# Order of loads, sums of squares and first projections at the head of a decoder block on 8 cores

**Profile.** How to read it: one execution, slowest core, us unless ns; L and a number is a source line. 1 busy time by engine, 2 the same in 40 slices (tenths; PEclk the granted TensorE clock), 3 DMA queues, 4 the chain that set the end, 5 groups by cost and what they waited for, 6 DMA issues and landing times.

```text
span 1872.6 us, 26106 instructions; the slowest of 8 cores (1865.4 to 1872.6 us)
## 1 busy us (share of the span) xinstructions
PE 1821.0 (97%) x9526; PEld 939.3 (50%) x9526; DVE 645.7 (34%) x1000; ACT 354.0 (19%) x598; POOL 532.2 (28%) x562
## 2 busy tenths in 40 slices
PE   4999999999999999999999999999999999999996
PEld 3888556544444444444444444444444444444665
DVE  6522355422222221234213321322232132224677
ACT  5323002111111113320000000000000000026555
POOL 1577512111211124441221122012112211247332
PEclk9999999999999999999999999999999999999998
DMA  9644545433344339776345433634543454331413
GB/s 245 119 82 71 94 70 97 91 72 68 68 85 92 72 70 194 153 119 119 56 89 90 66 72 68 102 57 72 98 68 72 76 90 68 68 68 19 84 68 113
DMA packets 60364, 165.80 MB, mean 89 GB/s; under 512 B 8912, under 2 KB 23376, under 8 KB 60240
## 3 DMA queue, kind: packets, MB, share of 16 engines
q0 software_dynamic: 36720, 133.71, 41.9%
q1 hardware_dynamic: 23520, 30.42, 5.3%
HBM read 285.14 MB, written 8.39 MB: 157 GB/s over the span
## 4 chain that ended last, share of the span: by engine, by line
PE 88%; SPq 7%; DMA 2%; DVE 2%; issue 1%; ACT 0%; DVEq 0%; POOLq 0%; ACTq 0%
PE bank L394 58%; PE bank L598 16%; PE bank L579 6%; PE bank L647 5%; SPq L1354 5%; PE bank L427 2%; SPq L1348 2%; DMA big<-wflat 1%; DMA big<-x_ph 1%; DVE big L1295 1%; DMA big<-big 0%; DVE big L1300 0%; ACT big L1048 0%; DVE big L1314 0%; SPq L1338 0%
## 5 line engine op out<-in xcount | busy, mean ns | idle before, releaser
L394 PE MATMUL bank<-big 128*128 128x512 bf16 (+6 forms) x6308 | 1249.4, 358 | 18.5 <-DMA big<-wflat 9.3
L394 PEld LDWEIGHTS bank<-big 128*128 128x128 bf16 (+1 forms) x6308 | 622.2, 99 | 623.0 <-issue 26.5
L598 PE MATMUL bank<-big 128*128 128x512 bf16 x1408 | 318.3, 379 | 1.3 <-DVE big L1254 1.3
L703 POOL DMA_DIRECT2D big<-wflat x253 | 139.0, 555 | 360.5 <-PE bank L394 306.5
L819 POOL TENSOR_TENSOR big<-big 128x512 f32<-128x512 f32 x88 | 111.2, 1263 | 446.8 <-ACT big L1002 446.8
L598 PEld LDWEIGHTS bank<-big 128*128 128x128 bf16 x1408 | 137.7, 98 | 167.6 <-issue 1.7
L1002 ACT ACTIVATE big<-big 128x512 f32<-128x512 f32 x88 | 55.4, 629 | 785.7 <-DVE big L1267 785.7
L1279 DVE TENSOR_TENSOR big<-big,bank 128x512 f32<-128x512 f32 x192 | 132.0, 688 | 168.7 <-PE bank L394 168.6
L1270 DVE TENSOR_TENSOR big<-bank,big 128x512 bf16<-128x512 f32 x88 | 60.9, 692 | 243.1 <-PE bank L394 232.6
L1267 DVE TENSOR_TENSOR big<-bank,big 128x512 f32<-128x512 f32 x88 | 60.9, 692 | 233.3 <-PE bank L598 233.1
L647 PE MATMUL bank<-big 128*128 128x384 bf16 (+1 forms) x768 | 119.0, 308 | 1.2 <-DVE big L1279 1.2
(11 more groups left out here) (106 smaller groups left out, 786.9 us busy)
## 6 DMA issues: line engine op xcount, KB each, us to landing
big<-wflat POOLq DMA_DIRECT2D x254, 512.0 KB, 7.0
big<-x_ph SPq DMA_DIRECT2D x16, 528.0 KB, 20.7
big<-x_res SPq DMA_DIRECT2D x16, 512.0 KB, 4.3
out<-big SPq DMA_DIRECT2D x8, 768.0 KB, 3.5
big<-big SPq DMA_DIRECT2D x128, 16.5 KB, 3.9
big<-big SPq DMA_DIRECT2D x128, 16.0 KB, 3.1
out<-big SPq DMA_DIRECT2D x4, 512.0 KB, 3.6
big<-taps SPq DMA_DIRECT2D x1, 576.0 KB, 34.8
```

What stands on the lines that cost most here:

```text
L394: r = e.matmul(out, lhsT=l, rhs=rh, start=(i == 0), stop=(i == n - 1))
L598: r = e.matmul(bank[tt][:, :], lhsT=w[:, kc, :], rhs=hg(kc)[:, half[tt]], start=(kc == 0), stop=(kc == 15))
L703: e.dma_start(out=slots[SLOT_OF[i]], in_=w_d[:, i * SLOT:(i + 1) * SLOT]).then_inc(d_w[SLOT_OF[i]], 16)
```

**Old kernel.**

| | before |
|---|---|
| time, median of 3 runs | 1872.57 us |
| time of the profiled execution | 1874.2 us |
| span of the slowest core (core 6) in it | 1872.6 us |
| TensorE matmul busy, share of the span | 97% |
| VectorE, ScalarE, GpSimd busy | 34%, 19%, 28% |
| granted TensorE clock, core 6, mean | 0.992 |

**Task.**

```python
def rmsnorm(x, g):
    xf = x.astype(jnp.float32)
    y = xf * lax.rsqrt(jnp.mean(xf * xf, axis=-1, keepdims=True) + EPS)
    return (y * g.astype(jnp.float32)).astype(x.dtype)
...
        n = rmsnorm(h, g_mix[i])
        proj = jnp.einsum("bsd,dc->bsc", n, w_in[i])
        a_h, a_b, a_c, glu_v, glu_g, gate_a, gate_b = jnp.split(proj, cuts, axis=-1)
...
        bv, bg = jnp.split(b_glu[i], 2)
        u = (glu_v + bv) * jax.nn.sigmoid(glu_g + bg)
        v = causal_depthwise_conv(u, conf_dw_w[i]) + conf_dw_b[i]
```

**Patch.** The first four pieces are issued together once the first quarter of x has landed, and each of the first three quarters of phase 1 is issued only when one of the pieces 1 to 3 has landed. TensorE takes both blocks 0 and 1 phase by phase (block 2 now runs after them, as the later ones do), and from phase 1 on the column sum comes after gv(0, h). The additions of the squares move from VectorE to GpSimd, between its loads. The table of taps is issued after piece 6 has landed, and the mask on u's halo (umask) of blocks 0 and 1 is issued by ScalarE inside block 2.

```diff
@@ -341,8 +341,8 @@
         return slots[SLOT_OF[PIDX[nm]]].rearrange("p (k c) -> p k c", k=k)
 
 
-    order = [(0, 0), (0, 1), (1, 0), (1, 1), (0, 2), (1, 2), (2, 0), (2, 1), (2, 2), (0, 3), (1, 3), (2, 3)]
-    order += [(j, h) for j in range(3, NJ) for h in range(NP)]
+    order = [(0, 0), (1, 0), (0, 1), (1, 1), (0, 2), (1, 2), (0, 3), (1, 3)]
+    order += [(j, h) for j in range(2, NJ) for h in range(NP)]
 
     def nb(j, h):
         return order.index((j, h))
@@ -456,36 +456,27 @@
                     r.then_inc(cv_full, 1)
 
 
-        for h in range(2):
+        gg(0, 0)
+        xsum(0)
+        gv(0, 0)
+        gg(1, 0)
+        gv(1, 0)
+        for h in range(1, NP):
             gg(0, h)
+            gv(0, h)
             xsum(h)
-            gv(0, h)
-        gg(1, 0)
-        gg(1, 1)
-        gv(1, 0)
-        gv(1, 1)
-        gg(0, 2)
-        xsum(2)
-        gv(0, 2)
-        gg(1, 2)
-        gv(1, 2)
-        for h in range(3):
-            gg(2, h)
-        xsum(3)
-        for h in range(3):
-            gv(2, h)
-        for j in range(3):
-            gg(j, 3)
-            gv(j, 3)
+            gg(1, h)
+            gv(1, h)
         e.wait_ge(x_std, 4)
-        for j in range(3, NJ):
+        for j in range(2, NJ):
             for h in range(NP):
                 gg(j, h)
             for h in range(NP):
                 gv(j, h)
             if j == 3:
                 conv_b(0)
-            conv_b(j - 2)
+            if j >= 3:
+                conv_b(j - 2)
         conv_b(6)
 
         def sums():
@@ -713,19 +704,34 @@
                     return
                 load()
 
-        e.wait_ge(d_x[0][2], 16)
+        def xadd(h, q):
+
+            n = 3 * h + q - 1
+            e.wait_ge(x_sq, 4 * h + q + 1)
+            if n:
+                e.wait_ge(x_add, n)
+            e.tensor_tensor(out=xacc[h % 2], in0=xacc[h % 2], in1=xsq[n % 2], op=ALU.add).then_inc(x_add, 1)
+
+
+        e.wait_ge(d_x[0][0], 16)
+        for i in range(3):
+            load()
+        for q in range(1, 4):
+            xadd(0, q)
+        for q in range(1, 4):
+            xadd(1, q)
+        for q in range(1, 4):
+            xadd(2, q)
+        e.wait_ge(d_x[3][0], 16)
         load()
-        for h in (1, 2):
-            e.wait_ge(d_x[h][2], 16)
-            load()
-            e.wait_ge(d_w[2 * h], 16)
-            load()
+        xadd(3, 1)
         e.wait_ge(d_x[3][2], 16)
         load()
         load()
-        e.wait_ge(d_x[3][3], 16)
-        load()
-        load()
+        xadd(3, 2)
+        xadd(3, 3)
+        for i in range(3):
+            load()
 
         mk3 = mask.unsqueeze(1).to_broadcast([128, ND * NP, 32])
 
@@ -903,19 +909,19 @@
         for q in range(4):
             xsquare(0, q)
         table(0, AF.Sqrt)
-        for q in range(3):
-            xsquare(1, q)
         xstd(0)
         table(1, AF.Sigmoid)
-        xsquare(1, 3)
         sig_b(0, 0)
+        xsquare(1, 0)
+        sig_b(1, 0)
+        for q in range(1, 4):
+            xsquare(1, q)
         table(2, AF.Sqrt)
         xsquare(2, 0)
-        xsquare(2, 1)
         xstd(1)
         table(3, AF.Sigmoid)
+        xsquare(2, 1)
         sig_b(0, 1)
-        sig_b(1, 0)
         sig_b(1, 1)
         xsquare(2, 2)
         xsquare(2, 3)
@@ -924,29 +930,29 @@
         xsquare(3, 1)
         xstd(2)
         table(5, AF.Sigmoid)
+        xsquare(3, 2)
         sig_b(0, 2)
         sig_b(1, 2)
-        xsquare(3, 2)
         xsquare(3, 3)
-        sig_b(2, 0)
-        sig_b(2, 1)
         table(6, AF.Sqrt)
         xstd(3)
         table(7, AF.Sigmoid)
-        sig_b(2, 2)
-        for j in range(3):
-            sig_b(j, 3)
-            umask(j)
+        sig_b(0, 3)
+        sig_b(1, 3)
         e.wait_ge(x_inv, 4)
         e.activation(out=rq2, in_=rq, func=AF.Square).then_inc(x_r2, 1)
         e.wait_ge(x_g, 64)
-        for j in range(3, NJ):
+        for j in range(2, NJ):
             for h in range(NP):
                 sig_b(j, h)
+                if j == 2 and h == 1:
+                    umask(0)
+                    umask(1)
             umask(j)
             if j == 3:
                 evict_b(0)
-            evict_b(j - 2)
+            if j >= 3:
+                evict_b(j - 2)
         evict_b(6)
 
         def zsilu(j):
@@ -1071,14 +1077,6 @@
                 e.tensor_scalar(out=xg[:, kc, h, :], in0=xT[:, h, kc, :], scalar1=prm[:, P_G + kc:P_G + kc + 1], scalar2=None,
                                 op0=ALU.mult).then_inc(x_g, 1)
 
-        def xadd(h, q):
-
-            n = 3 * h + q - 1
-            e.wait_ge(x_sq, 4 * h + q + 1)
-            if q > 1:
-                e.wait_ge(x_add, n)
-            e.tensor_tensor(out=xacc[h % 2], in0=xacc[h % 2], in1=xsq[n % 2], op=ALU.add).then_inc(x_add, 1)
-
         def xinv(h):
             e.wait_ge(x_std, h + 1)
             e.reciprocal(out=rq[:, h, :], in_=rq[:, h, :]).then_inc(x_inv, 1)
@@ -1103,48 +1101,40 @@
             e.scalar_tensor_tensor(out=u[:, j % 4, h, :], in0=pv, scalar=prm[:, P_BV + j:P_BV + j + 1], in1=sg[n % 4],
                                    op0=ALU.add, op1=ALU.mult).then_inc(gv_dve, 1)
 
-        def xpart(h, q):
-            xgain(h, q)
-            if q:
-                xadd(h, q)
-
         for q in range(4):
-            xpart(0, q)
-        for q in range(3):
-            xpart(1, q)
+            xgain(0, q)
         xinv(0)
         gate_b(0, 0)
-        xpart(1, 3)
         glu(0, 0)
-        xpart(2, 0)
-        xpart(2, 1)
+        xgain(1, 0)
+        gate_b(1, 0)
+        glu(1, 0)
+        for q in range(1, 4):
+            xgain(1, q)
+        xgain(2, 0)
         xinv(1)
         gate_b(0, 1)
         glu(0, 1)
-        gate_b(1, 0)
+        xgain(2, 1)
         gate_b(1, 1)
-        xpart(2, 2)
-        xpart(2, 3)
-        glu(1, 0)
         glu(1, 1)
-        xpart(3, 0)
-        xpart(3, 1)
+        xgain(2, 2)
+        xgain(2, 3)
+        xgain(3, 0)
         xinv(2)
         gate_b(0, 2)
         glu(0, 2)
+        xgain(3, 1)
         gate_b(1, 2)
         glu(1, 2)
-        xpart(3, 2)
-        xpart(3, 3)
-        for h in range(3):
-            gate_b(2, h)
-        for h in range(3):
-            glu(2, h)
+        xgain(3, 2)
+        xgain(3, 3)
         xinv(3)
-        for j in range(3):
-            gate_b(j, 3)
-            glu(j, 3)
-        for j in range(3, NJ):
+        gate_b(0, 3)
+        glu(0, 3)
+        gate_b(1, 3)
+        glu(1, 3)
+        for j in range(2, NJ):
             for h in range(NP):
                 gate_b(j, h)
             for h in range(NP):
@@ -1335,7 +1325,10 @@
         e.dma_start(out=prm, in_=prm_d).then_inc(d_prm, 16)
         for h in range(NP):
             for q in range(4):
+                if h == 1 and q < 3:
+                    e.wait_ge(d_w[1 + q], 16)
                 e.dma_start(out=xT[:, h, 4 * q:4 * q + 4, :], in_=x_d[:, h, 4 * q:4 * q + 4, :]).then_inc(d_x[h][q], 16)
+        e.wait_ge(d_w[6], 16)
         e.dma_start(out=tab, in_=tab_d.rearrange("p (g e) -> p g e", g=32)).then_inc(d_tab, 16)
 
         e.wait_ge(x_ss, 4)
```

**After the run.** New time over old: 1.0156, so slower.

The changed kernel takes 1900.13 us (median of 4 runs, 1899.93 to 1900.83) against 1872.0 us before (median of 4; 1869.75 to 1872.57 in three of them): ratio 1.0156, 95% interval 1.0142 to 1.017. It is slower by 28 us.

What follows compares the result with a forecast made beforehand. TensorE bounds the kernel (97% busy), weights its first 105 us. Removing 13.5 us and adding 7 to 8 for slower sums, with x later unsized, was expected to net 6 us less: 1872.6 - 6 = 1866.5 us, range 1858 to 1876.

Steps and rivals of the forecast that it cites:

- The waits that were to go, 13.5 us: TensorE in the kernel's first 105 us: the new order can remove three waits and a slower clock, 13.5 us together.
- The two waits for weights: TensorE idle in the head until weight pieces 1 and 3 come: 1.97 and 7.35 us, removable by issuing four pieces at once.
- The one ahead of the convolution: TensorE's wait for the transposed u ahead of the second convolution: 1.50 us, removable by placing blocks 0 and 1's masks earlier.
- The fourth term: Slower TensorE clock after the idle time for piece 3: 32 matmuls in 6.34 us, some 2.7 us more, removable.
- The slower sums, 7 to 8 us: Column sums of phases 0 to 3: GpSimd's additions and ScalarE's late squares hold TensorE up about 2 us each, 7 to 8 in all.
- 7 us of groups for each phase: TensorE's work per phase in the head under the new order, once four pieces are issued at once: 7 us of groups.
- x lands later behind the pieces: Loads in the head: phase 1 of x lands later, behind the weight pieces; no size given.
- The way to the other side: Head: closed chain of square, GpSimd addition, column sum costs 5 us or more per phase; head some 6 later, 1878; no separate chance.

**Why the prediction was wrong.**

It gave 1866.5 us, in a range of 1858 to 1876; the kernel took 1900.1. It expected 6 us less and got 28 more.

**The main cause.** VectorE's gains, which scale x and feed the first projection, reach TensorE late: waits on them grow from 2.3 to 30.6 us and the slower clock behind such gaps costs some 7.6 us more (what the time leaves once waits and work at full clock are taken off), against 9.7 us of waits for weights that go. Two parts of the change make the gains late.

First, they are held up by the additions that moved to GpSimd. A gain takes 350 ns; while GpSimd adds, it takes up to 2807. With the additions put back on VectorE, all else as changed, no gain took over 358 ns and the kernel took 1888.4 us, 12 us less. With those additions on VectorE and 12 more on GpSimd whose results nobody read, it took 1903 us, 15 more. So it is not the longer way through the sum but the two engines in each other's way. This agrees with the Trainium skill, "SBUF — State Buffer", section "Who interferes with whom": VectorE and GpSimd share a pair of SBUF ports, a tensor_scalar that runs in a 2-port mode and a GpSimd instruction exclude each other for a whole instruction, and so do a VectorE instruction with two SBUF inputs and a GpSimd instruction that reads SBUF. The traces agree with both: the gain of 2807 ns beside additions of 2.41 us, and an addition on GpSimd that took 3.13 us where one on VectorE had begun before it. That the gains run in such a mode no trace shows by itself.

Second, the new order gives TensorE only two blocks per phase, 9.0 us of groups and sum, while VectorE makes most of a phase's gains behind the reciprocal and gates of the phase before. With the additions on VectorE, VectorE idled 4.82 us for the square root behind one phase's sum, made the next phase's gains only behind the gates that followed, and a phase took 17.4 to 17.8 us. With the gains of phases 2 and 3 moved ahead, TensorE's 9.1 us of waits on them went, 7.3 us of waits at the column sums came, and the time fell by 6.6 us. The old order had a third block to work on meanwhile; that this is what hid the late gains is read from the two orders, and no run gave the new one a third block.

**The waits that were to go, 13.5 us.** The two waits for weights went (1.97 and 7.35 us). The one ahead of the convolution (1.50) went while TensorE came there 26 us later, so the masks' new place is not what removed it: with the additions back on VectorE it was 3.87 us on the slowest core, and 3.53 with the gains moved ahead as well. The fourth term, 2.7 us of slower clock, did not go: in the head the slower clock costs 16.0 us after the change and 8.4 before.

**The slower sums, 7 to 8 us.** The prediction let each column sum (the matmuls that add the squares up over the partitions) wait about 2 us for GpSimd's additions. The length of an addition was right (2.6 us estimated, 2.41 measured), its place was not. The column sums waited 2.2 us in all, as before the change, because the gate's projection ahead of them was later still.

**The step that failed.** The addition was priced by its own time on its own engine and at the instruction that reads its result; what it does to another engine's work beside it was no term of the sum, and it cost about 12 us. And the sum counted 7 us of groups for each phase as if VectorE's gains came in time; that they would not, in an order with two blocks per phase, was no term either. In place of 7 us of groups and 2 of the sum a phase took 18.8 to 22.8 us, and with the additions on VectorE still 17.4 to 17.8.

**x lands later behind the pieces.** The prediction said this of phase 1, without a figure; it came in phase 0 first, where the waits on gains of late quarters rose to 7.5 us. With the loads alone the kernel took 1.0018 of the time before (1.0007 to 1.003), some 3 us more: what the weights save is eaten by the quarters that wait for them.

**The way to the other side.** The prediction's strongest rival was a chain of square, addition and column sum, closed over ScalarE's order, with 1878 us: right that a phase would be longer than its groups, wrong on the member that sets it and on the size. With the additions held until each phase's gains were made, the column sums did wait 24.3 us, and the kernel took 1906 us: the chain becomes the limit once the gains are out of its way.

**What stays open.** Medians of the spans of undisturbed cores (granted clock 0.985 or more): 1866.1 us before, 1871.2 with the loads alone, 1882.7 with the new order of TensorE, ScalarE and VectorE too and the additions on VectorE, 1892.0 as changed. The three steps, 5, 12 and 9 us, are differences in that sequence, and the new order was not run with the old loads; the gains early took 8 us back from the second. How the rest of the second step splits between the closed chain, the clock and the wait for the transposed u was not measured.

**What to carry to other kernels.**

Before work is moved to GpSimd, look at what VectorE does at that time: where both work out of SBUF one of them may stand still for the other's whole instruction (here a gain of 0.35 us took up to 2.81), and the price shows on VectorE's instruction, not on the one that was moved. When an order is cut finer, check that each in-order engine makes the input of the next piece before it takes up the output of this one. And loads brought forward push back others on the same queues: count the late ones too.

**What the runs showed of the hardware.**

VectorE gets hardly a turn between additions that follow each other on GpSimd. In the changed kernel 16 gains beside three such additions took 10.82 us, and TensorE's rows show about two gains let through for each addition of 2.4 us (waits of 2.15, 2.02 and 2.04 us, with two matmuls between them), though a gain is only 0.35 us long. A VectorE instruction with an operand in PSUM ran through an addition in its usual 0.49 us.
